# The last norm's scale and shift by channel, and one head's query weights kept in place

### Which function is being tuned?

```python
x = layer_norm(ALPHA * x + mix, ln1_g, ln1_b)
ffn = peer_ffn(x, w_query, sub_keys, expert_u, expert_v)
x = layer_norm(ALPHA * x + ffn, ln2_g, ln2_b)

def layer_norm(x, g, b):
    mu, var = mean(x), mean((x - mu) ** 2)
    return (x - mu) * rsqrt(var + EPS) * g + b

def peer_ffn(x, w_query, sub_keys, expert_u, expert_v):
    qry = (x @ w_query).reshape(T, 8, 2, 128)           # 8 heads, 256 columns of w_query each
    ...                                                  # two top-16 lists per head, their best 16 pairs
    h = gelu(sum(expert_u[idx] * x))                     # 128 experts per token
    return sum(gate * h * expert_v[idx])
```

### What does the change do?

The last norm's scale and shift are loaded as a tile of 128 partitions by 16 columns (`ln2T`, one element per descriptor). A new step, `spread`, runs once for each block on TensorE: 16 matmuls of a broadcast column of `ln2T` against the identity write scale and shift to all partitions of banks 3, 4, 5 and 7. The last norm reads them from there, in two halves of 512 columns, for all blocks. The 8 KB per partition that scale and shift had take the columns of head 7 of `w_query`, which are loaded once and used for all three computations of that head. `spread` stands in tick 0 of the next window (in tick 20 of the last window for the last block), and the first scores of block 3 in window 1 move from tick 2 to tick 3 and wait for block 0's norm.

```diff
+KEPT = 7
+LN_BANKS = (3, 4, 5, 7)
...
     if b:
-        pairs += [(1, ("ffn", b - 1)), ...
+        pairs += [(0, ("spread", b - 1)), (1, ("ffn", b - 1)), ...
+    if b == NB - 1:
+        pairs.append((20, ("spread", b)))
...
-            more, t = [(1, ("load_x", 2)), (1, ("load_x", 3))], 2
+            more, t = [(1, ("load_x", 2)), (1, ("load_x", 3))], 3
...
-PIECES = [_s for _s in PLAN if _s[0] in ("mix", "query") or (_s[0] == "p2" and _s[1][1] % 4 == 0)]
+PIECES = [_s for _s in PLAN if not (_s[0] == "query" and _s[1][1] == KEPT) and
+          (_s[0] in ("mix", "query") or (_s[0] == "p2" and _s[1][1] % 4 == 0))]
...
+        ln2T = sb("ln2T", [P, 2 * KC])
-        ln2 = linear_sb[:, 1024:3072].rearrange("p (a d) -> p a d", a=2)
+        kept = linear_sb[:, 1024:3072].rearrange("p (k n) -> p k n", k=KC)
...
             load_ln(ln1, 0, ln1_in)
+                for a in range(2):
+                    row = ln[2 + a:3 + a, :].rearrange("a (k p) -> p (a k)", p=P)
+                    sp_eng.dma_start(ln2T[:, a * KC:(a + 1) * KC], row).then_inc(ln2_in, 16)
...
                 elif step == "load_late":
-                    load_ln(ln2, 2, ln2_in)
+                    sp_eng.dma_start(kept, wq_v[:, :, KEPT * QW:(KEPT + 1) * QW]).then_inc(kept_in, 16)
...
+            def spread(b):
+                if b == 0:
+                    pe.wait_ge(ln2_in, 32)
+                    pe.wait_ge(w_exp, TILE1[2, 1] + 1)
+                    pe.wait_ge(x1T_copied, 2)
+                    pe.wait_ge(oT_copied, ORD["copy_oT", (1, 1)])
+                else:
+                    pe.wait_ge(y_ready, b)
+                    pe.wait_ge(x1T_copied, NB)
+                for i in range(4):
+                    for k in range(4):
+                        c = (i // 2) * KC + (i % 2) * 4 + k
+                        mm = t.matmul(bank[LN_BANKS[i]][:, k * P:(k + 1) * P], ln2T[:, c:c + 1].to_broadcast([P, P]),
+                                      ident[:], start=True, stop=True)
+                mm.then_inc(ln2_spread, 1)
...
             def z(n):
+                    if b == 3:
+                        pe.wait_ge(y_ready, 1)
...
             def turn(b, i):
+                    if (b, i) == (2, 1):
+                        pe.wait_ge(y_ready, 1)
...
             def query(b, h):
+                if h == KEPT:
+                    pe.wait_ge(kept_in, 16)
+                    wq = kept
...
-            def normalise_halves(y, b, mean, value, rstd_sem, ln_sb, done):
+            def normalise_out(b):
+                dve.wait_ge(rstd2, b + 1)
+                dve.wait_ge(ln2_spread, b + 1)
                 for n in range(2):
+                    y = acc[:, n * 512:(n + 1) * 512]
+                    st(v.scalar_tensor_tensor(out=y, in0=y, scalar=mv2[:, 0:1], in1=bank[LN_BANKS[n]][:],
                                               op0=ALU.subtract, op1=ALU.mult))
                     st.wait()
+                    ins = v.scalar_tensor_tensor(out=y, in0=y, scalar=rstd_2[:], in1=bank[LN_BANKS[2 + n]][:],
+                                                 op0=ALU.mult, op1=ALU.add)
...
-                    (normalise if arg < NB - 1 else normalise_halves)(acc[:], arg, mv2, rstd_2, rstd2, ln2, y_ready)
+                    normalise_out(arg)
```

More of the change, by code:

```diff
@@ L261, in window @@
     if b:
-        pairs += [(1, ("ffn", b - 1)), (1, ("variance2", b - 1)), (2, ("root2", b - 1)), (3, ("normalise2", b - 1)),
+        pairs += [(0, ("spread", b - 1)), (1, ("ffn", b - 1)), (1, ("variance2", b - 1)), (2, ("root2", b - 1)), (3, ("normalise2", b - 1)),
                   (3, ("store", b - 1))]
+    if b == NB - 1:
+        pairs.append((20, ("spread", b)))
     pairs.append((10 if b else 0, ("acc", b)))
@@ L460, in hybrid_layer @@
         piece_in = [sem(f"piece_in{i}") for i in range(WST)]
+        ln2_spread, kept_in = sem("ln2_spread"), sem("kept_in")
         act_steps, dve_steps, pool_steps, made = (sem(n) for n in ("act_steps", "dve_steps", "pool_steps", "made"))
@@ L537, in _ @@
             load_ln(ln1, 0, ln1_in)
+            with nc.allow_non_contiguous_dma(reason="the last norm's gains and shifts by channel"):
+                for a in range(2):
+                    row = ln[2 + a:3 + a, :].rearrange("a (k p) -> p (a k)", p=P)
+                    sp_eng.dma_start(ln2T[:, a * KC:(a + 1) * KC], row).then_inc(ln2_in, 16)
             for step, arg in PLAN:
+                if step == "query" and arg[1] == KEPT:
+                    continue
                 if step in ("mix", "query") or (step == "p2" and arg[1] % 4 == 3):
@@ L824, in query @@
             def query(b, h):
-                n = PIECE_AT["query", (b, h)]
                 blocks = MADE_WITH[b]
@@ L832, in query @@
                     pe.wait_ge(sc_copied, b * PH + h)
-                pe.wait_ge(piece_in[n % WST], 16 * (n // WST + 1))
-                wq = piece[n % WST].rearrange("p (k n) -> p k n", k=KC)
+                if h == KEPT:
+                    pe.wait_ge(kept_in, 16)
+                    wq = kept
+                else:
+                    n = PIECE_AT["query", (b, h)]
+                    pe.wait_ge(piece_in[n % WST], 16 * (n // WST + 1))
+                    wq = piece[n % WST].rearrange("p (k n) -> p k n", k=KC)
                 for i, m in enumerate(blocks):
@@ L888, in _ @@
                     state_update(arg)
+                elif step == "spread":
+                    spread(arg)
                 elif step == "z":
@@ L1297, in normalise @@
                                        op0=ALU.mult, op1=ALU.add).then_inc(done, 1)
-            def normalise_halves(y, b, mean, value, rstd_sem, ln_sb, done):
-                dve.wait_ge(rstd_sem, b + 1)
+            def normalise_out(b):
+                dve.wait_ge(rstd2, b + 1)
+                dve.wait_ge(ln2_spread, b + 1)
                 for n in range(2):
-                    half = slice(n * 512, (n + 1) * 512)
-                    st(v.scalar_tensor_tensor(out=y[:, half], in0=y[:, half], scalar=mean[:, 0:1], in1=ln_sb[:, 0, half],
+                    y = acc[:, n * 512:(n + 1) * 512]
+                    st(v.scalar_tensor_tensor(out=y, in0=y, scalar=mv2[:, 0:1], in1=bank[LN_BANKS[n]][:],
                                               op0=ALU.subtract, op1=ALU.mult))
                     st.wait()
-                    v.scalar_tensor_tensor(out=y[:, half], in0=y[:, half], scalar=value[:], in1=ln_sb[:, 1, half],
-                                           op0=ALU.mult, op1=ALU.add).then_inc(done, 1)
+                    ins = v.scalar_tensor_tensor(out=y, in0=y, scalar=rstd_2[:], in1=bank[LN_BANKS[2 + n]][:],
+                                                 op0=ALU.mult, op1=ALU.add)
+                    if n or b == NB - 1:
+                        ins.then_inc(y_ready, 1)
+                    else:
+                        st(ins)
+                st.wait()
             def copy_scores(b, h):
@@ L1465, in _ @@
                 elif step == "normalise2":
-                    if arg == 0:
-                        dve.wait_ge(ln2_in, 32)
-                    (normalise if arg < NB - 1 else normalise_halves)(acc[:], arg, mv2, rstd_2, rstd2, ln2, y_ready)
+                    normalise_out(arg)
 def kernel(**inputs):
```

### What did one profiled run look like?

The page is one execution under the profiler, slowest core; times in us unless marked ns, Lnnn a source line. Parts: engine busy times, 40 slices in busy tenths (PEclk is TensorE's granted clock), DMA queues, the critical chain, the costliest instruction groups (busy, mean ns, idle before and its releaser), DMA issues.

```text
span 1567.2 us, 12383 instructions
## 1 busy us (share of the span) xinstructions
PE 1302.1 (83%) x3588; PEld 632.4 (40%) x3588; DVE 1114.8 (71%) x2462; ACT 587.3 (37%) x1605; POOL 598.8 (38%) x529
## 2 busy tenths in 40 slices
PE   8997999979889899889767898887866777777776
PEld 3454455435445444444333444444422333223222
DVE  0226778857788776887897776788888867677655
ACT  0322323455356454543233243333333433333322
POOL 0001334443434434444345344444454443443331
PEclk9998999988989999999888999999998899999999
DMA  8446999999999999999999999999999999999995
GB/s 280 170 167 245 392 397 398 392 417 396 414 411 414 417 415 420 409 412 416 406 393 407 415 417 416 415 398 408 423 422 421 409 413 421 421 421 421 422 422 231
DMA packets 119043, 607.50 MB, mean 388 GB/s; under 512 B 11696, under 2 KB 37312, under 8 KB 53312
## 3 DMA queue, kind: packets, MB, share of 16 engines
q0 software_dynamic: 73728, 536.90, 83.3%
q1 hardware_dynamic: 45248, 69.82, 12.6%
HBM read 604.59 MB, written 2.10 MB: 387 GB/s over the span
## 4 chain that ended last, share of the span: by engine, by line
DMA 43%; PE 39%; DVE 7%; issue 4%; ACT 4%; POOL 2%; SPq 0%; DVEq 0%; POOLq 0%; ACTq 0%
DMA ring<-in_experts_dram,idx 39%; PE bank L869 17%; PE bank L837 5%; PE bank L639 4%; PE bank L668 2%; DVE ring L1379 2%; DMA linear_sb<-in_experts_dram,idx 2%; PE bank L636 2%; PE bank L670 2%; POOL ring L614 2%; DMA wst<-in_w_query_dram 2%; PE bank L809 1%; DVE acc L1395 1%; ACT small L1127 1%; ACT diag L1133 1%
## 5 line engine op out<-in xcount | busy, mean ns | idle before, releaser
L869 PE MATMUL bank<-ring,diag 128*128 128x512 f32 x1472 | 737.0, 643 | 195.9 <-ACT diag L1133 186.8
L614 POOL DMA_INDIRECT ring<-in_experts_dram,idx x460 | 533.6, 1160 | 850.6 <-PE bank L869 504.3
L869 PEld LDWEIGHTS bank<-ring,diag 128*128 128x128 f32 x1472 | 285.0, 203 | 586.1 <-issue 287.8
L1379 DVE CUSTOM_DVE_ANT_0 ring<-ring,linear_sb 128x1024 f32<-128x1024 f32 x227 | 275.3, 1222 | 145.2 <-DMA ring<-in_experts_dram,idx 144.1
L1379 DVE CUSTOM_DVE_ANT_0 ring<-ring,x_first 128x1024 f32<-128x1024 f32 x233 | 281.0, 1223 | 104.6 <-DMA ring<-in_experts_dram,idx 103.7
L1123 ACT ACTIVATE small<-small 128x2 f32<-128x2 f32 x255 | 51.9, 203 | 640.4 <-DVE small L1379 639.5
L1133 ACT ACTIVATE diag<-ident,small 128x128 f32<-128x128 f32 x410 | 147.7, 396 | 8.3
L1127 ACT ACTIVATE small<-small 128x1 f32<-128x1 f32 x510 | 122.4, 287 | 8.4
L1395 DVE SCALAR_TENSOR_TENSOR acc<-ring,small,acc 128x1024 f32<-128x1024 f32 x92 | 117.6, 1279 | 9.5 <-DVE small L1369 5.0
L869 PE MATMUL bank<-linear_sb,diag 128*128 128x512 f32 x176 | 91.5, 645 | 25.6 <-ACT diag L1133 25.6
L924 ACT ACT_TABLE_LOAD x52 | 66.7, 1283 | 87.9 <-DVE small L1341 32.6
(11 more groups left out here) (194 smaller groups left out, 1166.5 us busy)
## 6 DMA issues: line engine op xcount, KB each, us to landing
wst<-in_w_query_dram SPq DMA_DIRECT2D x24, 1024.0 KB, 26.3
wst<-in_w_out_dram SPq DMA_DIRECT2D x12, 1024.0 KB, 11.5
ring<-in_w_in_dram SPq DMA_DIRECT2D x4, 2048.0 KB, 10.4
wst<-in_w_in_dram SPq DMA_DIRECT2D x8, 1024.0 KB, 13.3
ring<-in_experts_dram,idx POOLq DMA_INDIRECT x460, 14.7
ring<-in_xT_dram SPq DMA_DIRECT2D x4, 512.0 KB, 7.1
wst<-in_w_in_dram SPq DMA_DIRECT2D x4, 512.0 KB, 8.1
wst<-in_w_in_dram SPq DMA_DIRECT2D x1, 2048.0 KB, 9.2
```

The costliest lines, as they stand in the source:

```text
L614: g.indirect_dma_start(rows[s], None, experts, bass.IndirectOffsetOnAxis(ap=idx[:, col:col + 1], axis=0)).then_inc(landed[s], 16)
L869: mm = t.matmul(bank[n][:], diag[:, s, :], rows[s][:, D + n * 512:D + (n + 1) * 512], start=VALS[m] == (VALS[b * SLOTS - 1] if b else 0) + ...
L1379: ins = v.tensor_tensor_reduce(u, u, x_sb[b], 1.0, 0.0, ALU.mult, ALU.add, dots[:, t:t + 1])
```

### How long did it take before?

| what | value |
|---|---|
| median of 3 runs | 1569.35 us (1569.11 to 1569.84) |
| the profiled execution, its span | 1569.14 us, 1567.2 us |
| TensorE, VectorE, ScalarE, GpSimd busy | 83%, 71%, 37%, 38% of the span |
| queue of the gathers (q0) | 536.90 MB, 83.3% of 16 DMA engines' span |
| queue of the plain loads and stores (q1) | 69.82 MB, 12.6% of 16 DMA engines' span |
| chain that ended last | DMA 43%, TensorE 39%, VectorE 7% |
| 60 to 100 us: DMA share | 0.38 |
| load of the 1,024 gains by channel, `gT` (4.0 KB) | 9.8 us from issue to landing |

### Faster or slower?

Change in run time: -0.53%.

| | before | after |
|---|---|---|
| first comparison, median | 1569.23 us (4 runs) | 1559.57 us (1557.70 to 1563.33, 4 runs) |
| ratio, 95% interval | | 0.9947 (0.9935 to 0.9960) |
| the profiled execution, its span | 1569.14 us, 1567.2 us | 1563.33 us, 1561.3 us |
| bytes moved | 607.50 MB | 604.38 MB |

The kernel became faster by 0.53%, or 8.3 us by the ratio; the two medians lie 9.7 us apart. The profiled execution of after is the longest of its four, 3.8 us above their median, so its rows show the mechanism and not the full gain.

A forecast was written before the change was run, and what follows sets the result against it. The prediction took the DMA engines to bound the kernel from about 150 us to the end: 1569.35 - 8.2 (bytes) + 0.2 (all additions) = 1561.3 us, with a range of 1557.5 to 1565.5.

The forecast's parts named there:

- The bytes: Net 3 x 1.049 MB of loads removed, all inside the full DMA stretch, taken to save 8.2 us.
- The small loads: Near 70 us, where the DMA share is 0.38, 2,048 added descriptors of 4 bytes should cost nothing.
- a spread is 2.8 us: TensorE's 16 added matmuls per block take 2.8 us, beside 2.71 us of TensorE idle at the window's start.
- some 3 to 5 us in which no gather place comes free: In window 1, block 3's first scores wait for the norm, holding up gather places for 3 to 5 us.
- The norm in halves: VectorE's last norm, done in two halves, costs about what it did before.
- seven or eight gathers are under way: During window 1's wait, about 15 us of transfer is under way, so the queues should not run dry.
- The strongest way to a slower kernel: TensorE's spreads and a 5 us wait reach the gathers: 16 us against 8 saved, about 1577 us; slower had chance 0.05.

### Why was the prediction right?

**The main cause is the 3.15 MB that are no longer moved.** As the prediction said, the kernel is bound by its 16 DMA engines: their busy share was 1.01 to 1.02 in every stretch between 150 and 1500 us before the change. The change takes out three loads of head 7 and two copies of scale and shift, and adds one load. With the spreads, the new norm and the moved plan kept, but head 7's three loads and the two copies put back in place of the one kept load, the kernel took 1567.74 us beside 1567.52 for the kernel before, ratio 1.0001 (0.9991 to 1.0010): the whole gain is in the transfers. The changed kernel has 0.9947 and, timed again, 0.9945 (0.9929 to 0.9960). It is the bytes of the transfers and not their packets: leaving out the two copies alone, 288 packets with 1.05 MB, brought 3.6 us (2.2 to 5.0), and loading the kept columns two times more, 2,080 packets with 2.10 MB, cost 6.4 to 6.7 us.

**The bytes were sized well.** The prediction took 8.2 us, between 7.5 (bytes at the stretch's rate) and 8.9 us (2.8 us per MB, the plain queue's share of the span divided by its MB). Measured were 8.3 and 8.6 us. Over the largest difference in bytes, from before to the kernel in which two more heads share the kept columns from block 1 on, 7.33 MB brought 19.0 us (ratio 0.9879, 0.9861 to 0.9896): 2.6 us per MB, with 2.2 to 3.0 by the interval. The gathers-only stretch at 421 GB/s would be 2.4 us per MB, so the interval doesn't tell a dearer plain byte from an equal one. The Trainium skill, "DMA: Bandwidth & Descriptors", section "Anatomy of one DMA — SWDGE (gpsimd) path", has a slope of 1 us per 436 KB for transfers that GpSimd issues; an estimate by it is 7.2 us for these bytes. The runs had more, by a little over 1 us.

**The gain falls where the loads were, as far as single profiles can tell.** Between the stores of the blocks' outputs, from the timelines of SyncE (start in us; the last block up to its first half's store):

| kernel | block 0 stored | to block 1's | to block 2's | to block 3's |
|---|---|---|---|---|
| before | 560.17 | 360.79 | 333.32 | 309.09 |
| after, first profile | 560.20 | 359.42 | 329.15 | 308.78 |
| after, profiled again | 555.39 | 358.26 | 329.90 | 309.11 |
| two heads from block 1 on | 556.20 | 353.54 | 324.62 | 308.42 |

The last stretch has no weight loads in any of them and stays at 308 to 309 us. In the two in the middle SyncE issues 14 loads of 1 MB before the change, 12 after it, and 8 where two more heads share the kept columns. Together they take 694.1 us, then 688.6 and 688.2 in the two profiles of after, then 678.2: 5.5 to 6.0 us for the first 2.10 MB, and 16.0 us for 6.29 MB. A single stretch doesn't price a load: of the last kernel's further gain, three loads went from the first of the two for 4.7 us and one from the second for 5.3. The first stretch says nothing, as two executions of the same changed kernel differ by 4.8 us in it; their kept loads already went out at 319.02 and 313.97 us. The lines themselves, of before, of after's first profile, and of after profiled again:

```profile
560.17 0.35 SPq L566 DMA_DIRECT2D out_dram<-acc  x1
...
920.96 0.36 SPq L566 DMA_DIRECT2D out_dram<-acc  x1
1254.28 0.36 SPq L566 DMA_DIRECT2D out_dram<-acc  x1
```

```profile
560.20 0.35 SPq L579 DMA_DIRECT2D out_dram<-acc  x1
...
919.62 0.36 SPq L579 DMA_DIRECT2D out_dram<-acc  x1
1248.77 0.36 SPq L579 DMA_DIRECT2D out_dram<-acc  x1
```

```profile
555.39 0.35 SPq L579 DMA_DIRECT2D out_dram<-acc  x1
...
913.65 0.36 SPq L579 DMA_DIRECT2D out_dram<-acc  x1
1243.55 0.36 SPq L579 DMA_DIRECT2D out_dram<-acc  x1
```

**The small loads cost nothing, as said.** The 2,048 descriptors of 4 bytes for scale and shift by channel were issued from 78.9 us, and the pair landed 9.1 and 9.6 us after its issues. The next load that SyncE issues, of `w_out`, went out at 99.37 us where it had at 98.58, and SyncE had been 0.8 us later already at its load of `keys`, 37.50 against 36.72 us. These small loads stand far below the 512 bytes that the Trainium skill, "DMA: Bandwidth & Descriptors", section "Specifications", names as the smallest for full rate. From 60 to 100 us the DMA share was 0.40 with them, so there was room; what they would cost in a full stretch no run tried.

**TensorE's additions were mis-sized, without effect.** The step was "a spread is 2.8 us" (the 16 matmuls that bring scale and shift to all partitions), from a row of four 128x128 matmuls with 0.71 us. It measured 3.73 us. The row's four records were two matmuls of the source, as a float32 matmul leaves two records here, so counted rightly that row would have said 5.7 us. That is too much, as a single record shows 0.27 us but those of a long row follow each other 0.11 us apart; two errors in part cancelled. The step "some 3 to 5 us in which no gather place comes free", while block 3's first scores wait for block 0's norm, was too long: TensorE waited 1.08 us for the norm, since the first scores stand a tick later and a pair of values ran ahead of them. The norm in halves was to cost "about what it did": at block 0 it took 2.97 us (557.20 to 560.17) where it had taken 2.59. All of it stayed off the path that sets the end, 4 x 3.73 = 14.9 us of new TensorE work included.

**Why they stay off it, and where that ends.** The prediction's reason was that "seven or eight gathers are under way", about 15 us of transfer, so that a short wait doesn't run the queues dry. The reason held, but its count was too high and didn't fit its own time: seven or eight gathers of 1.05 MB are 17 to 20 us at 421 GB/s. In the trace of the kernel before, five had been issued and had not landed at 555.04 us, where the prediction counted them (starts 540.37, 542.08, 550.23, 551.95 and 553.67 us; the one before them landed at 553.5). What a longer stand does was seen in another kernel, whose head 5 of block 0 also used the kept columns (the same work, with head 7's weights for heads 5 and 6 too). TensorE stood there for 18.25 us, as that head comes before the kept load in the plan, and GpSimd issued no gather between 312 and 338 us. At 312 us five gathers were again under way with 4.5 MB left, 10.7 us of transfer. With 2.6 MB of plain loads beside them the DMA engines stayed full for about 17 us, to nearly 330 us, and were all but idle for the 8 us after that (share 0.01 and 0.02). That kernel had 80.8 us of its span outside the two queues' times, where the others had 64 to 67, and it lost with this more than half of what its 6.29 MB should have brought: it gained 5 us on the changed kernel instead of 15 to 18. Additions of 1 to 4 us didn't empty the queues; a stand of 18 us did.

**The strongest way to a slower kernel**, 16 us of additions that reach the gathers and a time of about 1577 us, didn't happen: with the additions alone the ratio was 1.0001, and its interval ends at 1.0010, or 1.6 us.

What stays open: whether a byte in rows of 1 KB costs more than one in rows of 4 KB. With only the copies left out (4 KB rows) the kernel gained 3.6 us for 1.05 MB (2.2 to 5.0), with the kept columns loaded two times more (1 KB rows) it lost 6.4 to 6.7 us for 2.10 MB. The intervals overlap widely, and no run was made for it. Nor do the runs tell how long a stand the queues bear between the 1 to 4 us that cost nothing and the 18 us that did.

### What carries over to other kernels?

When the DMA share is at 1.0 over the whole body, count bytes: a megabyte taken off the plain queue was worth 2.6 us here (2.2 to 3.0), and 15 us of work on a TensorE that was 83% busy cost nothing that could be measured. So a place in SBUF is worth most to what is loaded most often: 8 KB per partition of constants, which TensorE can spread from 64 bytes per partition in 3.7 us, paid more as a place for weights that had been loaded three times. Before a buffer is shared more widely, look up at which tick its load is issued and at which its first reader stands, for one stand longer than the transfers under way (some 17 us here) eats the bytes' gain.

### What did the runs show of the hardware?

- Without a new gather from 312 us on, the DMA engines stayed full to nearly 330 us. They had five gathers under way with 4.5 MB left, and 2.6 MB of plain loads. After it the share fell to 0.01 within 4 us.
- In a kernel that was bound by its DMA engines, the time went with the bytes of the plain queue and not with its packets: 3.6 us for 288 packets with 1.05 MB, 6.4 to 6.7 us for 2,080 packets with 2.10 MB.
- A load of 1,024 elements of 4 bytes landed in 9.1 to 9.8 us, alone (9.8) or in a pair (9.1 and 9.6).
- Sixteen float32 matmuls of 128x128 against a broadcast column, 32 records, took 3.73 us at a granted clock of 1.00 (the level of 2.4 GHz), 0.23 us each.
